# Forgetting attention on Trainium2: the two cross products of a head's scores as one matmul 128 rows deep

### What is the reference?

```python
def swept_attention(q, k, v, scale, chunk_causal, cum_logf=None):
    for i in range(S // Q_BLOCK):
        q0, q1 = i * Q_BLOCK, (i + 1) * Q_BLOCK
        logits = jnp.einsum('bqhd,bkhd->bhqk', q[:, q0:q1], k[:, :q1]) * scale
        if cum_logf is not None:
            logits = logits + (c_q - c_k)          # running sums of log forget gates
        logits = jnp.where(allowed, logits, -jnp.inf)
        p = jax.nn.softmax(logits, axis=-1)
        outs.append(jnp.einsum('bhqk,bkhd->bqhd', p, v[:, :q1]))
```

### Which lines change?

For a FOX head, the first two of the three matmuls per key tile become one, 128 rows deep. The tile `k_rest` now holds the remaining keys in partitions 0 to 63 and the leading keys again in partitions 64 to 127; the tile `q_rest` holds the leading queries in partitions 0 to 63 and the remaining queries in 64 to 127. Their product is the sum of the two cross products. The third matmul (69 rows) stays, and MLA heads stay as they were. Two more DMAs per FOX head fill the upper halves: `fk_lead` once more (64 x 2048 float32) and 64 x 256 of the leading queries.

```diff
-    loads = [8 if x else 6 for x, h in heads]
+    loads = [10 if x else 6 for x, h in heads]
...
-                        todo += [(k_rest[b][0:HD, :], a["fk_rest"][h]), (q_rest[b][0:HD, :], a["q_rest"][0:HD, H + h, :])]
+                        todo += [(k_rest[b][0:HD, :], a["fk_rest"][h]), (k_rest[b][HD:P, :], a["fk_lead"][h])]
+                        todo += [(q_rest[b][0:HD, :], a["q_lead"][0:HD, H + h, :]), (q_rest[b][HD:P, :], a["q_rest"][0:HD, H + h, :])]
...
-                        nc.tensor.matmul(out, kl[0:r, ks], qr[0:r, qs], start=True, stop=False)
-                        nc.tensor.matmul(out, kr[0:r, ks], ql[0:r, qs], start=False, stop=False)
+                        if x:
+                            nc.tensor.matmul(out, kr[:, ks], qr[:, qs], start=True, stop=False)
+                        else:
+                            nc.tensor.matmul(out, kl[0:r, ks], qr[0:r, qs], start=True, stop=False)
+                            nc.tensor.matmul(out, kr[0:r, ks], ql[0:r, qs], start=False, stop=False)
                         ins = nc.tensor.matmul(out, kl[0:f, ks], ql[0:f, qs], start=False, stop=not diagonal)
```

### Where does the old version spend its time?

The page is one execution under the profiler, slowest core; times in us unless marked ns, Lnnn a source line. Parts: engine busy times, 40 slices in busy tenths (PEclk is TensorE's granted clock), DMA queues, the critical chain, the costliest instruction groups (busy, mean ns, idle before and its releaser), DMA issues. The chain is left out here.

```text
span 1231.2 us, 14152 instructions; the slowest of 8 cores (1201.0 to 1231.2 us)
## 1 busy us (share of the span) xinstructions
PE 1019.7 (83%) x5018; PEld 830.7 (67%) x5018; DVE 649.6 (53%) x1383; ACT 454.4 (37%) x803; POOL 287.5 (23%) x276
## 2 busy tenths in 40 slices
PE   3979865996799779877981299999999989889798
PEld 3867644785687557666770167777777878778677
DVE  3788627533333334234543233755373787987384
ACT  4466436322232223223331224242424256346441
POOL 2104713000000001001000252453233365542000
PEclk9989886998899889988995555575656688889799
DMA  6746756499889989997999842443344457552671
GB/s 213 253 151 211 220 209 196 113 122 112 141 175 102 99 163 134 116 116 137 129 92 133 201 121 73 92 101 83 92 110 110 111 127 156 160 127 54 244 282 38
DMA packets 150438, 172.98 MB, mean 140 GB/s; under 512 B 74248, under 2 KB 120720, under 8 KB 145440
## 3 DMA queue, kind: packets, MB, share of 16 engines
q1 hardware_dynamic: 146224, 157.22, 64.5%
q0 software_dynamic: 4144, 14.86, 4.1%
HBM read 116.67 MB, written 55.38 MB: 140 GB/s over the span
## 5 line engine op out<-in xcount | busy, mean ns | idle before, releaser
L1644 ACT ACTIVATE at_probs<-at_st 128x512 f32<-128x512 f32 (+1 forms) x96 | 50.6, 527 | 239.0 <-PE at_st L1514 127.4
L1740 DVE TENSOR_REDUCE at_chunk_max<-at_s 128x1 f32<-128x512 f32 x96 | 65.0, 690 | 128.3 <-PE at_s L1480 68.4
L824 POOL TENSOR_TENSOR ke_x_rest<-key_xT,ke_x_lead 128x1024 fp32r<-128x1024 f32 x16 | 38.5, 2404 | 385.8 <-ACT ke_x_lead L925 385.8
L1030 DVE TENSOR_SCALAR ke_stat<-ke_stat 128x1 f32<-128x1 f32 x16 | 2.4, 152 | 217.2 <-ACT ke_junk L930 217.2
L113 PE MATMUL ow_blk<-ow_w_rest,ow_x_lead 128*128 128x512 f32 (+1 forms) x176 | 73.1, 416 | 33.3 <-DVE ow_w_rest L508 33.3
L1510 PE MATMUL at_st<-at_q_rest,at_k_lead 64*128 64x128 f32 (+7 forms) x256 | 97.1, 379 | 1.5 <-DVEq L1754 1.5
L1512 PE MATMUL at_st<-at_q_lead,at_k_lead 69*128 69x128 f32 (+7 forms) x256 | 96.2, 376 | 0.0
L1480 PE MATMUL at_s<-at_k_lead,at_q_lead 69*128 69x512 f32 (+1 forms) x96 | 50.3, 575 | 42.9 <-DMA at_q_rest<-scratch_q_rest 35.6
L1529 PE MATMUL at_o<-at_p_lead,at_v_rest 128*66 128x256 f32 (+3 forms) x256 | 83.1, 333 | 3.0 <-DVE at_p_rest L1760 1.8
L1511 PE MATMUL at_st<-at_q_lead,at_k_rest 64*128 64x128 f32 (+7 forms) x256 | 85.2, 333 | 0.0
L1760 DVE TENSOR_TENSOR at_p_rest<-at_probs,at_p_lead 128x512 fp32r<-128x512 f32 (+1 forms) x96 | 75.5, 787 | 6.5 <-ACT at_p_lead L1645 5.1
(11 more groups left out here) (402 smaller groups left out, 2821.7 us busy)
## 6 DMA issues: line engine op xcount, KB each, us to landing
ow_w_raw<-in_w_own SPq DMA_DIRECT2D x40, 512.0 KB, 5.7
me_w_raw<-in_w_mix SPq DMA_DIRECT2D x10, 1024.0 KB
key_xT<-in_xT SPq DMA_DIRECT2D x16, 512.0 KB, 7.6
ke_x_tok<-in_x SPq DMA_DIRECT2D x16, 512.0 KB
key_w<-in_w_key SPq DMA_DIRECT2D x24, 256.0 KB, 3.9
scratch_fv_lead<-ke_fv_lead SPq DMA_DIRECT2D x16, 264.0 KB, 11.4
scratch_fv_rest<-ke_fv_rest SPq DMA_DIRECT2D x16, 264.0 KB, 15.1
scratch_mv_lead<-ke_mv_lead SPq DMA_DIRECT2D x16, 264.0 KB, 6.0
```

Source lines behind the costliest of these rows:

```text
L1740: v.tensor_reduce(chunk_max[r, i % 2, t, w:w + 1], s_ps[use % 2][r, :], AX.X, ALU.max).then_inc(s_out, 1)
```

### How long did it take before?

| | us |
|---|---|
| time, median of 3 runs | 1278.87 (1277.31 to 1286.23) |
| profiled execution, span of the slowest core (core 0) | 1231.2 |
| spans of the 8 cores in it | 1201.0 to 1231.2 |
| PE busy / PEld busy on core 0 | 1019.7 / 830.7 |
| DVE / ACT / POOL busy on core 0 | 649.6 / 454.4 / 287.5 |

### What was expected?

TensorE alone was taken to bound the FOX heads, TensorE and DVE in turn the MLA heads. Core 4's 48.3 us plus 3.6 at the start gave 1163, 68 below 1231.2; median 1278.9 - 68 = 1211 us, range 1192 to 1244 (forecast's own 1198 to 1228).

### What happened to the run time?

Change in run time: -6.2%.

| | us |
|---|---|
| changed kernel, median of 4 runs | 1205.75 (1197.54 to 1216.84) |
| kernel before, median of its 4 runs | 1282.55 (1277.31 to 1297.41) |
| ratio | 0.938, 95% interval 0.930 to 0.946 |
| profiled execution, span of the slowest core (core 7) | 1205.7 |
| spans of the 8 cores in it | 1185.2 to 1205.7 |

The ratios here use only executions in the faster of two states of the chip, and the medians use all. The median is 77 us less, where 68 were forecast, and the time lies in the forecast's own range (1198 to 1228). In two later jobs, beside other runs of the kernel before and on other chips, the changed kernel had ratios of 0.949 (0.943 to 0.955) and 0.941 (0.934 to 0.947).

A forecast was written before the change was run, and what follows sets the result against it.

The forecast's parts named there:

- What bounded the FOX heads: FOX scoring: TensorE alone, with two exposed weight loads per key tile at 64/69 row changes, 0.30 us each at low clock.
- 128 beside 69: New FOX matmul pair: weight loads hidden as in MLA heads, 0.43 us a pair at low clock, 0.24 at high.
- Rival B: FOX pair: loads stay exposed between 128 and 69 rows; only 20 us less on core 0, 1259 us; chance 0.05.
- rival C: FOX pair: full-depth loads exposed at each matmul, 0.17 us each at low clock; 26 us a head, 1236 us; chance 0.04.
- The new FOX head, 22.4 us: FOX head pace: the MLA head's 23.2 us, less 1.9 for score matmuls, plus 1.1 for mask matmuls.
- The matmul less: FOX head: one score matmul fewer per tile than an MLA head, 16 x 0.12 = 1.9 us at the high clock.
- The clock: TensorE's granted clock: FOX heads without exposed loads were supposed to reach the 0.88 of MLA heads, from 0.59.
- The start: First two heads: added loads arrive 2.5 and 5.1 us later, head 0's last 14 tiles save 8.7; net 3.6 saved.
- What I had put at nothing: MLA heads behind the FOX heads: expected to stay at 23 us, with no loss in the sum.
- device time takes in 47.7 us around the span: Base of the sum: the 68 us saved on the 1231.2 us span was subtracted from the 1278.9 us median.
- the term of core 4's pace: Core 4, taken as deciding: seven FOX heads from 29.3 to 22.4 us, 48.3 us saved.
- Rival A: FOX heads: granted clock stays low, 27.7 us a head, 1248 us, or 1230 with half the heads so; chance 0.16.

The follow-up runs named there:

- e1_full3: Kernel before with all three FOX score matmuls 69 rows deep, padded with zero rows; ratio to before 0.958, FOX heads 23.4 us.
- e2_all64: Kernel before with all three FOX score matmuls 64 rows deep (gates and row maximum left out, exponentials scaled); ratio 0.970, FOX heads 25.2 us.
- e8_mirrored: Kernel before, same matmuls in mirrored order on alternate key tiles, so 16 row-count changes a head instead of 32; ratio 0.967, FOX heads 26.0 us.
- e3_third64: Changed kernel with the other matmul of the pair 64 rows deep instead of 69, exponentials scaled; ratio to before 0.977, FOX heads 27.5 us.
- e4_loads: Kernel before plus the two added loads per FOX head, read by nothing; ratio to before 1.012, median 1268.67 us.
- b0_before: Kernel before, unchanged, profiled again; ratio 0.994, span 1260.1 us, FOX heads 30.4 us.
- a1_after: Changed kernel, unedited, run again in a later job; ratio to before 0.949, FOX heads 21.9 us.

### Why was the prediction right?

**What bounded the FOX heads.** Right: TensorE alone, by the exposed loads where the row count goes between 64 and 69. e1_full3, e2_all64 and e8_mirrored change the kernel before in nothing else that TensorE does, e3_third64 the changed one, and the FOX head follows: 32 changes 30.4 us, 16 changes 26.0, none 23.4 with three matmuls; 32 changes 27.5, none 21.9 with two. Most of what the change brings is thus not the merging of two products. It is that the merged one is deeper than 64 rows.

**128 beside 69.** Right; the pitch is that of the MLA heads, 0.21 at the low clock and 0.11 at the high one (0.12 in the earlier trace rows, with 256 columns). Rival B (exposed there too) and rival C (exposed at every full-depth load) are out. The rule of the Trainium skill on row groups ("TensorE: Matmul & The Clock Gate", What overlaps and what doesn't), by which C would hold, does not agree with the traces: loads for the same rows are hidden at 64, at 69 and at 96 rows. Its rule that a change of tiling mode drains the engine ("TensorEngine Tiling (Array Packing)", Key Properties) does: 64 rows against 69 or 128 would be such a change, 69 against 128 not, and only the former cost time here (0.50 and 0.21 us from start to start).

**The new FOX head, 22.4 us.** 21.4 in the first trace and 21.9 in the two others. The matmul less was sized at 1.9 us and showed 1.5 to 2.0. The clock was sized wrongly: I supposed 0.88 as in the MLA heads, it was 0.81 to 0.84. That the heads came out at or under 22.4 all the same means that another term of this model was too large; which, no run shows. Core 0 was to save 7 x 11.5 = 80.5 us; its FOX stretch went from 237.3 to 153.0, by 84.3.

**The start.** 3.6 us to be saved. Measured: from 53.0 to 50.4 and 49.0, so 2.6 and 4.0. The cost of the added loads is in it, which e4_loads shows by itself (5.6).

**What I had put at nothing, and was not: the MLA heads.** They went from 23.4 to between 24.1 and 24.5 us in every kernel with FOX heads under 25.5 us. The prediction had called this a part of its sum put at nothing. It is one head: on the mean of the cores the first MLA head went from 19.7 us in b0_before to 24.5 in a1_after, and the four behind it took 97.1 and 96.8 us together. On core 4, the eighth FOX head and the first two MLA heads are scored at these times, in b0_before:

```profile
997.30 0.45 SPq L1343 DMA_DIRECT2D at_k_lead<-scratch_mn_lead  x1
...
1017.00 0.45 SPq L1343 DMA_DIRECT2D at_k_lead<-scratch_mn_lead  x1
...
1043.89 0.45 SPq L1343 DMA_DIRECT2D at_k_lead<-scratch_mn_lead  x1
```

and in a1_after:

```profile
909.63 0.45 SPq L1344 DMA_DIRECT2D at_k_lead<-scratch_mn_lead  x1
...
934.25 0.45 SPq L1344 DMA_DIRECT2D at_k_lead<-scratch_mn_lead  x1
...
961.14 0.45 SPq L1344 DMA_DIRECT2D at_k_lead<-scratch_mn_lead  x1
```

The first MLA head takes 19.7 us there and 24.6 here, the second 26.9 in both. DVE carries work over from the FOX heads. The first MLA head alone on core 4, in the columns of the earlier trace rows, in b0_before and in a1_after:

```profile
997.30:1017.00 19.70, 19.28 (x152) 17.30 (x153) 13.66 (x24) 9.44 (x20) 8.32 (x6) 0.89 0.57 146
...
909.63:934.25 24.62, 20.95 (x152) 18.10 (x153) 20.40 (x43) 9.44 (x20) 10.83 (x9) 0.86 0.53 127
```

DVE has 43 instructions in it and not 24, and is busy for 20.4 us, which is more than the whole head took before. In a1_after TensorE waits in this head as follows, of which only 0.4 us for DVE are there in b0_before:

```profile
PE at_a L1583 <- DVE at_drive L1785: 1.2, 1, 1.2
PE at_st L1514 <- DVEq L1758: 1.1, 1, 1.1
PE at_a L1555 <- DVE at_drive L1785: 1.1, 1, 1.1
PE at_s L1481 <- DVE at_chunk_max L1744: 0.3, 1, 0.3
```

That is 3.7 us, and PE itself is busy for 1.7 us more, at a clock of 0.86 against 0.89. So 5 us are given back there. Core 4's five MLA heads, in b0_before:

```profile
997.30:1113.35 116.05, 103.44 (x766) 92.12 (x766) 90.58 (x150) 60.22 (x112) 64.03 (x44) 0.88 0.60 147
```

and in a1_after:

```profile
909.70:1030.60 120.90, 105.15 (x766) 93.00 (x766) 96.88 (x169) 60.15 (x112) 62.93 (x45) 0.87 0.60 143
```

**The base.** The sentence that device time takes in 47.7 us around the span was wrong: where the spans are known it is 1.7, and the first trace of before stands for a quicker execution than the timed ones. It did no harm to the sum, which is a difference of two spans. It did to the choice of the core: I let core 4 of that trace decide, with 29.3 us a FOX head. In b0_before the slowest cores (0 and 6, spans 1260.1) had 33.2 and 31.8 us, and in the changed kernel the FOX heads of all cores lie within 1.6 us of each other. What the slowest core saves is then, as an estimate, 7 x (33.2 - 22.7) = 73.5 us, less 5 for the MLA head, plus 3 for the start: some 71, beside 77, 81 and 72 between the medians of the three jobs. The forecast's 68 came so near partly by luck: the term of core 4's pace was too small, and that of the MLA heads, left out, went the other way.

**The clock.** Rival A, the clock staying low, did not come, but neither is its rise a thing apart: over all runs the FOX stretch's clock goes with its pace (0.66 to 0.69 at 30 to 31 us, 0.74 at 27.5, 0.78 at 25 to 26, 0.79 to 0.84 at 21.4 to 23.4). TensorE's records had it busy all the time before, at 0.59 on core 0. A change costs 0.30 us at the low clock, and at the high one (0.75 - 3 x 0.12) / 2 = 0.20 by the earlier trace rows, so 32 of them are worth 6.4 to 9.6 us by this estimate. How much of the measured 7.0 us a head is this itself and how much the clock that goes up without it, no run here tells apart.

### What carries over to other kernels?

Look at the row counts of neighbouring matmuls: going between 64 rows and 69 or 128 cost 0.30 us of TensorE at the low clock here and 0.2 at the high one, each way, more than the 256 columns of the matmul itself. Pad the shallow ones with zero rows (4% here), stack two of them (5 to 6%), or order them so that like stands beside like; the last needs no more work or memory and brought 3% here. And compare paces within a stage, not spans of single traces, where the stage ahead of it does not always take the same time.

### What did the runs show of the hardware?

- Five rows more made a matmul stream faster: 0.50 us from start to start with 128 and 64 rows (e3_third64), 0.21 with 128 and 69.
- With 128 weight columns, the pitch at the low clock is 0.21 us for 256, 192, 128 and even 64 moving columns alike (and the rows of e2_all64 and e1_full3 above at 192 and 128). At this clock a score matmul on a narrower block of queries took TensorE no less time.
- The same program reached `attend` at 681 us in one execution and at 724 in another, with spans of 1231 and 1260 us.
